# First feed-forward of a two-block model: 32 places for the sums of modulation tiles, turned into columns in one row per part

### What does this kernel compute?

```
c_act = silu(c)
mods = split(c_act @ w_ada + b_ada, 9)
sh1, sc1, gt1, sh2, sc2, gt2, sh3, sc3, gt3 = mods

h = modulate(rms_norm(x, g_ffn1), sh1, sc1)
x = x + 0.5 * gt1 * swiglu(h, w1_gu, w1_down)
...
def swiglu(h, w_gu, w_down):
    a, b = split(h @ w_gu, 2)
    return (silu(a) * b) @ w_down
```

### Which lines change?

`ada_acc` gets 32 places, over eight rows of `merged` instead of a part of one. DVE's `ada` writes place `s % 32`, where `s` counts the tiles from 0, and waits on `ada_done` for the tile 32 before (for the first 32 tiles: for the 16 of the head). DVE's loop over the middle up pairs is written out in the first feed-forward, so that each instruction has a constant place. On PE all sums between the units go; behind the last up unit of a part stands a row of sums: tiles 16 to 31 in part 0, 32 to 51 in part 1 (the first four are part 0's tail tiles), 52 to 67 in part 2. The wait on `mods_done` moves to the start of this row. `take_mods` at a part's end takes the columns of the row.

```diff
+ADA_SLOTS = 32
+ADA_UP = tuple(start + 2 * kc for start, kc in zip(ADA_PART, FF_PARTS))
...
-        ada_acc = [merged[:, 0, i * P:(i + 1) * P] for i in range(4)]
+        ada_acc = [merged[:, i // 4, i % 4 * P:(i % 4 + 1) * P] for i in range(ADA_SLOTS)]
...
             def ada(a, da=0):
-                u, acc = raw_of_ada(a), ada_acc[step_of(a) % 4]
-                straight = isinstance(da, int)
-                dve.wait_ge(landed[u % 4], 16 * (u // 4 + 1) + 8 * da)
-                if a >= ADA_HEAD_N + 4 or not straight:
-                    dve.wait_ge(ada_done, a - 3 + da)
+                a += da
+                u, s = raw_of_ada(a), step_of(a)
+                acc = ada_acc[s % ADA_SLOTS]
+                dve.wait_ge(landed[u % 4], 16 * (u // 4 + 1))
+                dve.wait_ge(ada_done, ADA_HEAD_N + max(s - ADA_SLOTS + 1, 0))
...
                     body(0, False)
-                    with dve.Fori(1, kc // 2 - 1) as i:
-                        body(i, False)
+                    if f == 0:
+                        for i in range(1, kc // 2 - 1):
+                            body(i, False)
+                    else:
+                        with dve.Fori(1, kc // 2 - 1) as i:
+                            body(i, False)
...
-                        take_mods(max(3 * DC, ADA_PART[part]), min(ADA_PART[part + 1], LATE_TILES[0]))
+                        take_mods(ADA_UP[part - 1] if part else 3 * DC, ADA_UP[part])
...
-                            if f == 0 and k == 2 and isinstance(i, int):
-                                pe.wait_ge(mods_done, (2, 6, 7)[part])
-                            if f == 0 and (k >= 2 or not isinstance(i, int)):
-                                ada(a0 + k - 2, 4 * i)
...
                     if f == 0:
-                        for a in range(a0 + 2 * kc - 2, a0 + 2 * kc):
+                        pe.wait_ge(mods_done, (2, 6, 7)[part])
+                        for a in range(ADA_UP[part - 1] if part else a0, ADA_UP[part]):
                             ada(a)
                     for c in range(DC):
                         unit(v0 + 2 * kc + c, G, first=(op_ready, j1) if c == 0 else None)
-                        if f == 0 and tail_tile(part, c, 2) is not None:
-                            ada(tail_tile(part, c, 2))
```

More of the change, by code:

```diff
@@ L1272, in ada @@
                     else:
-                        dve.wait_ge(ada_step, DC * step_of(a) + c + DC * da)
+                        dve.wait_ge(ada_step, DC * s + c)
                         ins = stt(acc, w, cact[:, c:c + 1], acc, ALU.mult, ALU.add)
@@ L2079, in _, with ada @@
             H, G, M = (hhi, hlo), (ghi, glo), (mem_hi, mem_lo)
[L2081 to L2086, removed]
+            def ada(a):
+                pe.wait_ge(ada_step, DC * (step_of(a) + 1))
+                nc.tensor.matmul(bank[7][:, a:a + 1], ada_acc[step_of(a) % ADA_SLOTS], ones[:, 0:1], start=True,
                                  stop=True).then_inc(ada_done, 1)
```

### Where does the old version spend its time?

How to read it: one execution, slowest core, us unless ns; L and a number is a source line. 1 busy time by engine, 2 the same in 40 slices (tenths; PEclk the granted TensorE clock), 3 DMA queues, 4 the chain that set the end, 5 groups by cost and what they waited for, 6 DMA issues and landing times. The chain is left out here.

```text
span 2149.0 us, 27234 instructions
## 1 busy us (share of the span) xinstructions
PE 2109.2 (98%) x10128; PEld 1709.0 (80%) x10128; DVE 1218.3 (57%) x1970; ACT 850.1 (40%) x1315; POOL 114.8 (5%) x117
## 2 busy tenths in 40 slices
PE   7999999999999999999999999999999999999998
PEld 7988888878777778878888887777777778888886
DVE  6886776755666445443333347778664454343443
ACT  7532222242344443342222236665775344232233
POOL 2000000022000000010000002000002000000001
PEclk9999999999999999999999999999999999999999
DMA  8655444534222224323333323112223212333332
GB/s 336 214 185 184 160 166 159 186 96 126 88 75 74 88 89 127 97 71 98 98 98 98 94 84 106 61 60 79 79 69 118 69 59 89 103 95 96 98 98 69
DMA packets 66777, 238.41 MB, mean 111 GB/s; under 512 B 7848, under 2 KB 10024, under 8 KB 65904
## 3 DMA queue, kind: packets, MB, share of 16 engines
q1 hardware_dynamic: 60768, 218.81, 31.7%
q0 software_dynamic: 3728, 16.08, 2.4%
q10 hardware_dynamic: 2176, 2.10, 0.3%
HBM read 230.12 MB, written 4.21 MB: 109 GB/s over the span
## 5 line engine op out<-in xcount | busy, mean ns | idle before, releaser
L2031 PE MATMUL bank<-hhi,whi 128*128 128x512 f32 x1504 | 595.0, 396 | 2.3 <-DVE wlo L1203 2.2
L2032 PE MATMUL bank<-hlo,whi 128*128 128x512 f32 x1504 | 586.0, 390 | 0.0
L2033 PE MATMUL bank<-hhi,wlo 128*128 128x512 f32 x1504 | 585.8, 389 | 0.0
L1203 DVE TENSOR_TENSOR wlo<-raw,whi 128x1024 fp32r<-128x1024 f32 (+1 forms) x352 | 428.7, 1218 | 273.1 <-ACT whi L595 270.5
L595 ACT ACTIVATE whi<-raw 128x1024 fp32r<-128x1024 f32 (+1 forms) x352 | 367.2, 1043 | 454.1 <-PE bank L2033 401.7
L2031 PE MATMUL bank<-ghi,whi 128*128 128x512 f32 (+1 forms) x936 | 358.8, 383 | 7.4 <-DVE glo L1212 4.4
L2032 PE MATMUL bank<-glo,whi 128*128 128x512 f32 (+1 forms) x936 | 355.2, 380 | 0.0
L2033 PE MATMUL bank<-ghi,wlo 128*128 128x512 f32 (+1 forms) x936 | 354.9, 379 | 0.0
L2031 PEld LDWEIGHTS bank<-hhi,whi 128*128 128x128 f32 x1504 | 282.4, 188 | 67.1 <-issue 6.2
L2033 PEld LDWEIGHTS bank<-hhi,wlo 128*128 128x128 f32 x1504 | 282.3, 188 | 60.1
L2032 PEld LDWEIGHTS bank<-hlo,whi 128*128 128x128 f32 x1504 | 282.6, 188 | 56.8 <-issue 0.7
(11 more groups left out here) (302 smaller groups left out, 1929.6 us busy)
## 6 DMA issues: line engine op xcount, KB each, us to landing
raw<-w SPq DMA_DIRECT2D x389, 512.0 KB, 3.6
work<-w SPq DMA_DIRECT2D x12, 512.0 KB, 11.2
raw<-w SPq DMA_DIRECT2D x16, 384.0 KB, 3.1
gated_in<-gated_in POOLq DMA_DIRECT2D x40, 64.0 KB, 1.9
gated_in<-w SPq DMA_DIRECT2D x4, 512.0 KB, 9.9
xT<-x_t POOLq DMA_DIRECT2D x1, 2048.0 KB, 12.0
kv_hbm<-work POOLq DMA_DIRECT2D x2, 1024.0 KB, 4.8
work<-w POOLq DMA_DIRECT2D x4, 512.0 KB, 5.3
```

The source lines that it names most:

```text
L1203: nc.vector.tensor_tensor(wlo[v % 2][:, 0:kc * P], raw[u % 4][:, 0:kc * P], whi[v % 2][:, 0:kc * P].bitcast(F32), ALU.subtract).then_inc(w ...
L2031: nc.tensor.matmul(dst, wh[:, ws], hi[:, c, :], start=c == 0, stop=False)
L2032: nc.tensor.matmul(dst, wh[:, ws], lo[:, c, :], start=False, stop=False)
L2033: ins = nc.tensor.matmul(dst, wl[:, ws], hi[:, c, :], start=False, stop=c == kc - 1)
```

### What were the times without the change?

| | |
|---|---|
| runs, us | 2152.03 median (2150.19, 2152.03, 2152.68) |
| span of the profiled execution, us | 2149.0 (the page gives no other time for it) |
| instructions | 27234 |
| DMA over the span | 238.41 MB, mean 111 GB/s |
| PE's matmuls of 128 x 512 on line 2031 | 396 ns each with hhi, 392 with ghi |
| DVE's splits, line 1203 | x352, mean 1218 ns |
| DVE's multiply-adds of a tile, line 1212 | x364, mean 352 ns |
| idle time of PE ahead of line 2031 (hhi) | 2.3 us, most of it ended by DVE's split |

### Faster or slower?

Change in run time: +0.25%.

The changed kernel takes 2156.68 us, the median of 8 runs (2155.27 to 2160.22), against 2152.11 us for the kernel before (8 runs, 2149.57 to 2152.80): ratio 1.0025, 95% interval 1.0016 to 1.0034. It is slower, by 4.6 us; 2157.3 was forecast. The execution with the profile took 2155.27 us, its span 2153.4, against 2149.0 before.

A forecast was written before the change was run, and what follows sets the result against it. PE was taken to bound the first feed-forward. -1.0 (sums) + 1.5 (waits) + 4.8 (clock) = +5.3 us took the span from 2149.0 to 2154.3; with 3.0 from span to median, 2157.3 us, range 2152 to 2161.

The forecast's parts named there:

- Removed and added: First feed-forward on PE: 12.65 us of sums between and behind units go, rows costing 11.62 us come: -1.0 us.
- rival of cheaper rows: Sums in PE's rows cost 0.111 us from the fourth on, 5.8 us in all, clock kept: 2145.2 us; chance 0.04.
- Waits that come back: PE waits for DVE's splits in part 0 (1.17 us) and the first tail (0.34 us): 1.5 us, bounds 0 and 1.5.
- DVE's take of eight columns: Queues behind part 0's row before the second down unit's split; some 3 us of cover, so no cost to PE.
- The clock: PE's granted clock falls to 1.2 GHz at each of three new rows, 1.6 us each: 4.8 us, bounds 0 and 9.6.
- three short rows in the head: Nearest existing one-column rows on PE; two of three had a clock fall, so falls were expected at the longer new rows.
- the clock stays: Rival: no fall at the new rows, only -1.0 and 0 to 1.5 us of waits: 2151.0 to 2152.5; chance 0.18.
- One each: One clock fall at each of the three new rows, 1.6 us apiece; three or four falls had chance 0.53.
- A row without gaps: By the skill's idle-gap rule a gapless PE row keeps the clock, 2152.5 us; the forecast held the head's trace against it.
- upper bound: Two clock falls at each new row, as its second half itself runs at 1.2 GHz: 9.6 us; five or six falls 0.12.

The follow-up runs named there:

- e5: The changed kernel with one needless 512-column matmul behind each sum of a row, 52 in all: 2164.97 us, ratio 1.0056 to the kernel before.
- e2: The kernel before, plus rows of 16, 20 and 16 needless one-column matmuls behind the last up unit of each part: 2170.71 us, ratio 1.0093.
- e1: The changed kernel with its rows cut into seven groups of four sums and three of eight, PE's loop written out: 2151.62 us, ratio 1.0001 to before.
- e4: The kernel before with only the 32 places, their waits and the loops written out, every sum left behind its unit: 2151.92 us, ratio 1.0001.
- e3: The changed kernel with one matmul in place of each row, 49 of the 52 sums left out: 2143.97 us, ratio 0.9962 to the kernel before.
- e7: The changed kernel run again without any edit, for a second trace: 2159.34 us in one run.
- e6: The kernel with groups of four and eight, its last 12 sums moved to replace filler matmuls at the next norm: 2148.00 us, 0.9986 to before.

### Why was the prediction right?

*Removed and added.* The stage is 60 units of 24 matmuls, 5.44 us each, and 7 of 18, 4.08 us each: 355.0 us. What lies above that is overhead. Before it was 13.6 us, of which the forecast gave 12.65 to the sums, 0.25 goes to a piece of other work in the first up unit, and 0.7 is waits and slower starts behind the triples. In the changed kernel it is 19.0. The row that met no fall took 3.49 us for 16 sums, forecast 3.58; the row of 20, with its fall only behind it, 4.38, forecast 4.46 (both from the spacing of unit starts less 5.44). Rows and falls together are 4.25 + 2.58 for part 0 (row, and what the next unit was too long), 4.38 + 1.75 for part 1 and 3.49 for part 2: 16.45 us, forecast 11.62 + 4.8 = 16.4. The rival of cheaper rows falls with this: a sum in a row is 0.22 us to its end.

*Waits that come back.* 1.6 us by what is left: 5.37 + 12.65 - 16.45. Forecast 1.5. By place the forecast had 1.17 in part 0 and 0.34 in the first tail; the spacings give about 1.0 and 0.4, and 0.2 in the second tail, which it did not have. So the right sum came partly from terms that were off by 0.2 each. Nor is it one wait: the forecast had all 1.17 before the tenth unit, which starts 49.90 us after the first (134.74 - 84.84) where before it took 51.20, so 1.30 of its 1.72 us are gained there, and the rest is lost in steps of 0.1 to 0.2 at several units, some of them later. DVE's take of eight columns did wait, 0.8 us, and cost PE nothing, as argued.

*The clock.* The step that decided: three short rows in the head were taken as a better guide for the new rows than the rival "the clock stays". (By the profile the first of them, 27.17 to 29.77 in the earlier trace rows, has 24 records and not 20; the argument does not hang on it.) e5 and e2 show that it is the rows. "One each" was not right: it was two, one and none in one execution, two, one and one in another. Three in all was on the mark in the profiled execution, which was the quickest of the eight runs; that the number came out is in part luck, as the second trace has four. Its granted clock over the whole span was 0.994, that of the other seven 0.992 or 0.993, so a typical run probably has a fall or two more, in the stage or the head; there is no trace of those seven. Outside the stage the two traces differ by 1.0 us the other way (the span grew by 4.4, the stage by 5.37): the kernel before had a fall near 1630 that the changed kernel's trace lacks, worth 1.6 by the earlier trace rows, and the first up unit of the kernel before starts 0.7 us earlier. Nothing there is touched by the change.

*A row without gaps.* PE was busy 2.60 of 2.60 us before the fall at 176.1 and 4.70 of 4.70 before that at 316.0. The Trainium skill ("TensorE: Matmul & The Clock Gate", section "Why this matters for your kernels") tells to avoid idle gaps of PE between bursts of matmuls. The trace does not agree that a queue without gaps is enough.

*What e1 and e4 add.* Places and written-out loops: nothing (e4). Sums away from the units without the falls: nothing gained either (e1), since what the sums no longer cost PE spends on waits for DVE's splits and on slower starts behind the groups. With a steady clock the stage would by these terms be 5.37 - 4.8 = 0.6 us longer than before, about what e1 measured (0.75), and the time near the upper end of the rival "the clock stays".

### What carries over to other kernels?

A busy share of 100% does not say that PE keeps its clock: look at the granted clock behind every row of narrow matmuls, and spread such work in short groups between wide ones or put it where PE waits anyway. Gathering small work into a row saved 0.024 us a piece here (0.246 - 0.222), while one fall of the clock cost 1.6 us, as much as 67 pieces save. Before removing work from the engine that sets the time, look at how far ahead of it the next engine is: of 12.65 us of sums only 7 were gained in e3 with nearly all of them gone.

### What was not expected of the hardware?

Two falls in a row behind one row of narrow matmuls: 6.8 us at 1.2 GHz in part 0 of both traces of the changed kernel, and twice in e2, with wide matmuls back to back for much of that time. The prediction had this as its upper bound, for a row that still runs when the clock falls, and the traces fit that. In the four stretches of 6.8 us the row had 1.5 us or more to go: they begin at about 176.1, 178.0 (e7), 321.2 and 440.6 us (e2), and the first unit behind the row at 177.65, 179.99, 323.55 and 443.47. In the four of 3.4 us it was over or had 0.3 us to go: 316.0 against 315.65, and by the same views 317.8 against 318.10 and 434.0 against 432.55 (e7), 181.2 against 180.68 (e2). No run was made to test it. The same row in the same program had no fall in one execution and one in the next (part 2). Groups of four and eight sums, 0.81 and 1.70 us long, had none in the traces of e1 and e6, and rows twice as long with wide matmuls between (7.26 us) none in that of e5.
